# Weighting, summing and turning gathered expert rows on TensorE with diagonal matrices, and an earlier load of the next layer's first projection pieces

### Which function is being tuned?

```python
def moe(h, ...):
    scores = sigmoid(t @ w_router)
    ...                                   # best group, then the top 2 experts in it
    w = w / sum(w)                        # two weights for each token
    act = silu(gate) * up * combine[..., None]
    return einsum('tef,efd->td', act, w_down_l)

# each layer
z = h @ w_in[l]                           # h = modulated RMSNorm(x)
...
x = x + gate2 * moe(...)
# after the last layer
y = rms_norm(x, final_norm_g)
```

### What was edited?

Two diagonal matrices for each token tile (w_diag: the identity times the first and the second weight) are made by VectorE at the expert tile with index 2. For each 128x128 block TensorE multiplies both gathered rows by their diagonal matrices, accumulating in PSUM: the result is the weighted sum, turned. ScalarE's scaling and VectorE's blend are gone. The load of the next layer's first two w_in pieces is issued by SyncE at i = N_TILES - 2 rather than after the loop, and ScalarE's copies into whi move up, the first ahead of keep_y(N_TILES - 2), the second ahead of keep_y(N_TILES - 1).

```diff
--- before.py
+++ after.py
@@ -557,6 +557,8 @@
 
         y_ab = [at(f"y_ab{t}", [P, 2, D], (20 + 8 * t) * K if t < 4 else Z + 104 * K) for t in range(TT)]
         sq_e = [at(f"sq_e{i}", [P, KD, P], Z + (112 + 4 * i) * K) for i in range(2)]
+        w_diag = at("combine_diag", [P, TT, 2, P], RT + 2560)
+        assert 2560 + 4 * TT * 2 * P <= 2560 + 320 * 17
         nx_ld = [sem(f"w_in_next_loaded{i}") for i in range(2)]
         nx_hi, nx_lo = sem("w_in_next_hi"), sem("w_in_next_lo")
         e_sq, e_sum, e_var, e_std, e_rstd = (sem(x) for x in (
@@ -614,7 +616,7 @@
         x_th, x_hk, x_pt, x_sg, x_gt, x_ac, x_ta, x_ak, x_dn, x_y0, x_y1 = (sem(x) for x in (
             "h_sel_turned", "h_T_kept", "gate_up_part_done", "gate_sigmoid_x", "gate_gated", "act_ready", "act_turned",
             "act_T_kept", "down_ready", "y_sel_first_half", "y_sel_second_half"))
-        m_za, m_zb, m_zt = (sem(x) for x in ("y_a_scaled", "y_summed", "y_turned"))
+        m_zd, m_zt = (sem(x) for x in ("combine_diag_ready", "y_turned_and_summed"))
         x_step = sem("moe_residual")
 
 
@@ -1997,6 +1999,10 @@
                                 sp.wait_ge(x_pt, N_PARTS * i + c + 1)
                                 for q in range(N_LISTS if i == 0 else SP_LISTS):
                                     load_part(c, q, *ahead_of[q])
+                        if i == N_TILES - 2 and not last:
+                            w_in = a["w_in"][layer + 1].rearrange("(k p) n -> p k n", p=P)
+                            for c in range(2):
+                                sp.dma_start(raw[c][:, :, :], w_in[:, :, c * WC:(c + 1) * WC]).then_inc(nx_ld[c], 16)
                         if i + 2 < N_TILES:
                             nxt = [list_load(i + 2, q) for q in range(SP_LISTS)]
                         if i >= 1:
@@ -2009,10 +2015,6 @@
                             sp.wait_ge(x_y1, i)
                             store_y(i - 1, range(N_LISTS))
                         now, ahead_of = ahead_of, nxt
-                    if not last:
-                        w_in = a["w_in"][layer + 1].rearrange("(k p) n -> p k n", p=P)
-                        for c in range(2):
-                            sp.dma_start(raw[c][:, :, :], w_in[:, :, c * WC:(c + 1) * WC]).then_inc(nx_ld[c], 16)
                     if last:
                         sp.dma_start(fin_bc[:, :], a["final_norm_g"].partition_broadcast(P)).then_inc(f_g, 16)
                     sp.wait_ge(x_y0, N_TILES)
@@ -2153,27 +2155,25 @@
                             slots[1] = [list_load(1, q) for q in range(SP_LISTS, N_LISTS)]
                         if i + 2 < N_TILES:
                             slots[i + 2] = [list_load(i + 2, q) for q in range(SP_LISTS, N_LISTS)]
+                    def next_hi(c):
+
+                        act.wait_ge(x_pt, N_PARTS * N_TILES)
+                        act.wait_ge(nx_ld[c], 16)
+                        act.activation(whi[c][:, :, :], raw[c][:, :, :], ACT.Copy).then_inc(nx_hi, 1)
+
+                    if not last:
+                        next_hi(0)
                     keep_y(N_TILES - 2)
                     swap_down(N_TILES - 1)
                     keep_act(N_TILES - 1)
                     store_y(N_TILES - 2, range(N_LISTS))
+                    if not last:
+                        next_hi(1)
                     keep_y(N_TILES - 1)
                     store_y(N_TILES - 1, (0, 1))
 
                     if not last:
-                        for c in range(2):
-                            act.wait_ge(nx_ld[c], 16)
-                            act.activation(whi[c][:, :, :], raw[c][:, :, :], ACT.Copy).then_inc(nx_hi, 1)
-                    def scale_a(t):
-                        act.wait_ge(y_ld[t], 32)
-                        act.activation(y_ab[t][:, 0, :], y_ab[t][:, 0, :], ACT.Copy, scale=w_ab[:, 0, t:t + 1]).then_inc(m_za, 1)
-
-                    scale_a(0)
-                    if not last:
-                        scale_a(1)
                         for t in range(TT - 1):
-                            if t + 2 < TT:
-                                scale_a(t + 2)
                             if t >= 2:
                                 act.wait_ge(e_sum, t - 1)
                             squares_act(act, t)
@@ -2182,8 +2182,6 @@
                         std_act(act, 0, e_var)
                     else:
                         for s in range(TT + 3):
-                            if s + 1 < TT:
-                                scale_a(s + 1)
                             if 2 <= s < TT + 2:
                                 t = s - 2
                                 act.wait_ge(f_t, t + 1)
@@ -2374,6 +2372,9 @@
 
                     for i in range(N_TILES):
                         if i == 2:
+                            for s in range(2):
+                                dve.tensor_tensor(w_diag[:, :, s, :], ident[:, :].unsqueeze(1).to_broadcast([P, TT, P]),
+                                                  w_ab[:, s, :].unsqueeze(2).to_broadcast([P, TT, P]), ALU.mult).then_inc(m_zd, 1)
                             dve.wait_ge(k_s, 16 * 2 * TT)
                         if i >= 2:
                             keep_y(i - 2)
@@ -2387,10 +2388,6 @@
                             dve.tensor_tensor(wlo[c][:, :, :], raw[c][:, :, :], whi[c][:, :, :].bitcast(F32),
                                               ALU.subtract).then_inc(nx_lo, 1)
                     for t in range(TT + 4):
-                        if t < TT:
-                            dve.wait_ge(m_za, t + 1)
-                            dve.scalar_tensor_tensor(out=y_ab[t][:, 0, :], in0=y_ab[t][:, 1, :], scalar=w_ab[:, 1, t:t + 1],
-                                                     in1=y_ab[t][:, 0, :], op0=ALU.mult, op1=ALU.add).then_inc(m_zb, 1)
                         if last and 3 <= t < TT + 3:
                             dve.wait_ge(e_std, t - 2)
                             dve.reciprocal(f_rs[:, t - 3:t - 2], f_sd[:, t - 3:t - 2]).then_inc(e_rstd, 1)
@@ -2527,11 +2524,15 @@
                         mm.then_inc(f_t, 1)
 
                     for t in range(TT):
-                        pe.wait_ge(m_zb, t + 1)
+                        if t == 0:
+                            pe.wait_ge(m_zd, 2)
+                        pe.wait_ge(y_ld[t], 32)
                         if t >= 2:
                             pe.wait_ge(x_step, t - 1)
                         for f in range(KD):
-                            mm = pe.transpose(flat(t % 2)[:, f * P:(f + 1) * P], y_ab[t][:, 0, f * P:(f + 1) * P], ident[:, :])
+                            for s in range(2):
+                                mm = pe.matmul(flat(t % 2)[:, f * P:(f + 1) * P], y_ab[t][:, s, f * P:(f + 1) * P], w_diag[:, t, s, :],
+                                               start=(s == 0), stop=(s == 1))
                         mm.then_inc(m_zt, 1)
                         if last and t >= 1:
                             turn_x(t - 1)
```

### What did one profiled run look like?

The page is one execution under the profiler, slowest core; times in us unless marked ns, Lnnn a source line. Parts: engine busy times, 40 slices in busy tenths (PEclk is TensorE's granted clock), DMA queues, the critical chain, the costliest instruction groups (busy, mean ns, idle before and its releaser), DMA issues. The chain is left out here.

```text
span 1917.3 us, 34709 instructions
## 1 busy us (share of the span) xinstructions
PE 1719.5 (90%) x13363; PEld 1347.9 (70%) x13363; DVE 956.8 (50%) x1849; ACT 720.9 (38%) x1394; POOL 501.2 (26%) x268
## 2 busy tenths in 40 slices
PE   5999999989999997888679999789899999777993
PEld 4899866679999974222278998567899998622232
DVE  4285476785667434111283853766756662601114
ACT  4453365553343431111154434655543342211113
POOL 1303510055546402000111023400655562200004
PEclk8999999999999998999879999999999999899996
DMA  7512277833342418997452221000323232789855
GB/s 278 197 45 67 91 254 248 271 120 132 138 149 66 167 66 314 356 330 292 134 179 103 67 67 37 1 1 1 111 66 100 67 116 85 282 316 408 288 177 197
DMA packets 170648, 305.95 MB, mean 160 GB/s; under 512 B 12531, under 2 KB 123251, under 8 KB 169717
## 3 DMA queue, kind: packets, MB, share of 16 engines
q1 hardware_dynamic: 146352, 227.07, 34.2%
q10 hardware_dynamic: 18372, 55.69, 7.9%
q0 software_dynamic: 5760, 20.97, 2.9%
HBM read 517.87 MB, written 41.68 MB: 292 GB/s over the span
## 5 line engine op out<-in xcount | busy, mean ns | idle before, releaser
L2465 PE MATMUL psum<-xw,h_T 128*32 128x512 f32 x1792 | 209.6, 615 | 25.9 <-DMA xw<-w_expert 23.7
L182 PE MATMUL psum<-whi,h_hi 128*128 128x256 f32 x720 | 210.0, 292 | 0.5 <-ACT v_tok L1012 0.5
L818 POOL TENSOR_TENSOR wlo<-raw,whi 128x2048 fp32r<-128x2048 f32 x25 | 115.3, 4610 | 362.6 <-ACT whi L898 362.6
L182 PE MATMUL psum<-whi,h_lo 128*128 128x256 f32 x720 | 203.5, 283 | 0.0
L182 PE MATMUL psum<-wlo,h_hi 128*128 128x256 f32 x720 | 203.5, 283 | 0.0
L2465 PEld LDWEIGHTS psum<-xw,h_T 128*32 128x32 f32 x1792 | 55.6, 112 | 159.5 <-issue 120.3
L978 ACT ACTIVATE prob<-psum,small_stats 128x640 f32<-128x640 f32 (+1 forms) x160 | 112.1, 706 | 134.6 <-DVE small_stats L1381 134.4
L1381 DVE TENSOR_REDUCE small_stats<-psum 128x1 f32<-128x640 f32 (+1 forms) x160 | 107.2, 712 | 97.0 <-PE psum L1685 72.5
L2361 DVE TENSOR_TENSOR gated_x<-psum,sig_x 128x256 f32<-128x256 f32 x28 | 11.9, 425 | 271.3 <-ACT sig_x L2073 271.3
L182 PEld LDWEIGHTS psum<-whi,h_hi 128*128 128x128 f32 x720 | 137.5, 191 | 3.0 <-issue 1.8
L182 PEld LDWEIGHTS psum<-wlo,h_hi 128*128 128x128 f32 x720 | 137.9, 192 | 0.0
(11 more groups left out here) (375 smaller groups left out, 4097.4 us busy)
## 6 DMA issues: line engine op xcount, KB each, us to landing
xw<-w_expert SPq DMA_DIRECT2D x376, 512.0 KB
xw<-w_expert ACTq DMA_DIRECT2D x296, 512.0 KB
raw<-w_in SPq DMA_DIRECT2D x46, 1024.0 KB, 5.4
wm_rest<-w_mod SPq DMA_DIRECT2D x40, 1024.0 KB, 5.3
y_rows<-y_sel SPq DMA_DIRECT2D x100, 128.0 KB, 7.3
h_sel<-h_rows ACTq DMA_DIRECT2D x22, 512.0 KB, 7.5
wm<-w_mod SPq DMA_DIRECT2D x4, 2048.0 KB, 16.6
raw<-w_out SPq DMA_DIRECT2D x8, 1024.0 KB, 5.1
```

Source lines behind the costliest of these rows:

```text
L182: mm = pe.matmul(dst, st, mv[q], start=start and n == 0, stop=stop and n == 2)
L818: pool.tensor_tensor(wlo[i % 2][:, :, :], raw[i % 2][:, :, :], whi[i % 2][:, :, :].bitcast(F32), ALU.subtract).then_inc(w_lo, 1)
L2465: mm = pe.matmul(psum[list_rows(q), i % 2, :], hT[i % 2][:, kc, q, :], xw[q][c][:, k * 512:(k + 1) * 512], start=(kc == 0), stop=(kc == KD ...
```

### How fast was the old version?

| | us |
|---|---|
| median of 3 runs | 1915.39 |
| lowest, highest | 1914.45, 1916.06 |
| span of the profiled execution | 1917.3 |
| TensorE (PE) busy | 1719.5 (90%) |
| VectorE (DVE) busy | 956.8 (50%) |
| ScalarE (ACT) busy | 720.9 (38%) |
| GpSimd (POOL) busy | 501.2 (26%) |

### What happened to the run time?

New time over old: 1.0033, so close to no change.

| | before | after |
|---|---|---|
| median, us | 1914.78 (20 runs) | 1920.45 (20 runs) |
| lowest to highest, us | 1909.87 to 1917.94 | 1914.82 to 1928.05 |
| ratio, 95% interval | | 1.0033 (1.0023 to 1.0044) |
| span of the profiled execution, us | 1917.3 | 1924.0 |
| PE busy, us | 1719.5 | 1742.5 |

What follows compares the result with a forecast made beforehand. Every step of each layer's tail (store, gather, weight and sum, turn) was taken to set the time, as nothing else can run; 2.7 - 0.2 + 1.3 + 4 = 7.8 us, less some for clock, gave 1908 us, between 1904 and 1912.5.

Steps and rivals of the forecast that it cites:

- Step 1: Layer 0's end, last store to first gather: loading the next projection's 2 MB after tile 12 gives back 2.7 us.
- The 0.2 us put down for ScalarE's two moved copies: Last expert tiles of layer 0: the two ScalarE copies that move up cost about 0.2 us.
- Step 2: Both ends: 2.61 us of weighting falls away, 16 products take 1.95 us at full clock; layer 0 gains some 1.3 us.
- Step 3: Layer 1's end: ScalarE loses two scalings of 1.15 us, VectorE a blend of 1.28 us; gain about 4 us.
- The way to the other side: Both ends: TensorE at half clock becomes the limit, each ends some 5 us later, 1922 us; chance of slower 0.04.
- The sum: Whole kernel: 2.7 - 0.2 + 1.3 + 4 = 7.8 us gained, less some for a falling clock: 1908 us.

### Why was the prediction wrong?

Forecast was 1908 us, between 1904 and 1912.5, a gain of 7 us; measured was a loss of 0.33%, 1920.45 us against 1914.78. Two ends are spoken of here: that of layer 0, from the last store of the experts' outputs to layer 1's first ScalarE instruction, and that of layer 1, from the first gather to the end of the kernel.

The main cause: TensorE's float32 products in place of its float32 turns. One product of 128x128 is two instructions, one turn is one, so a token tile went from 8 turns (1.04 us at full clock) to 16 products = 32 instructions (3.74 us at full clock), and TensorE became what the tiles of both ends wait for. With the load early and the old end, layer 0 took 31.6 to 31.8 us from its first gather to layer 1's first instruction; with the products 37.7 to 38.1: about +6.3 us. In layer 1 the old end took 39.2 to 40.2 us, the products 40.7 to 41.5: about +1.5 us. With the product of the second row left out, the same stretches took 29.7 and 34.5 us, and the kernel 1906.24 us, where the kernel before took 1916.38 beside it: the products pace them.

- *Step 1, the stores land sooner when the next projection's 2 MB are asked for at tile 12: 2.7 us.* Right. The wait from the last store to the first gather fell from 6.69 to 3.90 us; with the load at its old place and the products in, it was 6.76. The load passed at 368 GB/s in a stretch where TensorE waited for no DMA. Put into the kernel before alone, the early load brought 0.22% (ratio 0.9978, 0.9962 to 0.9994). With it the stretch from the first gather to layer 1's first instruction was also 1.2 us shorter, which the forecast had not counted: in the kernel before VectorE's split of the loaded piece ran beside the gathers, one of which took 2.43 us in place of 0.95; how much of the 1.2 us that makes was not measured. The 0.2 us put down for ScalarE's two moved copies did not show: from the end of the last expert product to the last store it is 0.84 us in both profiles (944.66 to 945.50 before, 939.52 to 940.36 after).
- *Step 2, sixteen products cost what one row of sixteen operations showed, 1.95 us at full clock.* This is the step that failed: a cost read at half its size. That row was a sum of squares of one tile, 8 products, recorded as 16 instructions. The loop in the source runs 8 times for each tile, while the turns, also a loop of 8, were recorded as 8; the two counts side by side showed it. The right term was 3.74 us, 1.8 us more for each tile, and in the later tiles of layer 0 it lies on the path, since the sums of squares (1.95 us) share the engine: 5.36 us a tile, where in the kernel before VectorE's blend (1.28 us) and addition to x_T (2.15 us) had set 3.3 us a tile. So layer 0, from its first gather to layer 1's first instruction, did not gain 1.3 us but lost 5.0.
- *Step 3, ScalarE's and VectorE's freed time shortens layer 1's end by 4 us.* The freeing was real, and worth nothing once TensorE paced each tile at 4.45 us: ScalarE's squares, 14.4 us from the first to the last before (1894.75 to 1909.17), took 16.2 (1899.68 to 1915.85). With the second row's product left out the same squares took 12.2 us, so the mechanism was there; the products' price ate it, and layer 1's end grew by 1.3 us.
- *The way to the other side, TensorE at half clock through both ends, 1922 us.* The limit was named rightly, its reason not. In layer 0's end the clock was 0.64 in the first 5.9 us of products and 1.00 from then on, in layer 1's 0.59 in the first 6.3 us and 1.00 behind them. At full clock the products were already too long. That its 1922 us lies near the 1920.45 measured is luck: it asked for 5 us more in each end, and layer 1's grew by 1.3.
- *The sum.* By the traces the ends lose 5.0 + 1.3 - 2.8 = 3.5 us (2.7 in a second profile of the same kernel). The parts measured one by one by the kernel's time add to +0.26%, within the interval of the whole (0.23 to 0.44%), and over six kernels, from half of the products (-10.5 us) to the products alone (+8.6 us), the times follow the ends in order, 0.8 to 2.8 us above them. So the products explain the sign and most of the size. By this, 2.8 of the 6.3 us (4.4 to 8.4) are not explained by the ends. A candidate was seen: a stretch of layer 1's attention, untouched by the change, was 3.4 to 3.5 us longer at a lower clock in three of three profiles with all products in both layers, and 0 to 2.6 us longer in the others. That the products of layer 0 bring it on is not borne out: a kernel that runs the same instructions up to there, with the old end in layer 1 alone, had 1.0 us. Other untouched stretches differ as much from profile to profile, so this part stays open.

The Trainium skill, in "FP8 and Floating Point Precision", section "TensorE Precision Notes", says that true float32 takes four passes through the array. The records here show two instructions for each product, 3.74 us / 32 = 117 ns each; an estimate by that page, 4 x 128 columns at 2.4 GHz = 213 ns, stands beside 2 x 117 = 234 ns measured, so the trace agrees in size.

### What carries over to other kernels?

Before a row's price is used, divide its count by the loop that issues it: a float32 matmul is counted twice here, a float32 transpose once, and the price of a product must not be taken per record. Folding a scaling and an addition into a transpose by diagonal matrices makes one cheap pass into four (two operands, two instructions each). Here the scaling, the blend and the 8 turns were worth more than 16 instructions a tile, but not 32: with the early load and the second row's product left out the kernel took 1906.24 us, with the early load and the old end 1910.19, and with all products 0.33% more than the kernel before. Two ideas in one change should be priced and timed apart: the early load alone gave 0.22%, and the products alone cost 0.45%.

### What was not expected of the hardware?

- The clock rose sooner under the products than under the turns. In the first 6 us from the first turn on, the granted clock was 0.50 in all six ends with turns of the eight profiles; from the first product on it was 0.53 to 0.75 in all ten ends with products. Layer 0's end before, from the first turn on (columns as in the windows above):

```profile
962.03:968.70 6.67, 3.91 (x17) 3.11 (x17) 4.70 (x11) 3.24 (x3) 3.96 (x4) 0.50 0.95 354
968.70:974.96 6.26, 6.26 (x33) 6.26 (x33) 6.26 (x18) 4.09 (x4) 0.00 (x0) 0.55 0.25 100
```

  Turns and then sums ran for 13 us at 0.50 and 0.55, the second half without a gap; the products of the kernel after were at 1.00 after their first 5.9 us. The Trainium skill, "TensorE: Matmul & The Clock Gate", Part 4 (PE-mode transpose), says that transposes do not count as busy for the clock in the way that matmuls do. The traces are in line with that, but the turns also had gaps in the first half (3.91 us busy of 6.67), where the products had none, so no run here shows it by itself.
- The same attention code ran 0 to 3.5 us longer from profile to profile, with the clock at 0.78 or 1.00 over the same 15 us of work. An effect of 3 us in this kernel is therefore not read from one pair of spans, only from stretches cut at the same instructions.
- A gather on GpSimd that met VectorE's split of a loaded piece took longer: 2.43 us in the kernel before, 3.02 us with the products alone, where the gathers that met nothing took 0.93 to 0.97 us. In all eight profiles it ended 0.8 us behind the split, so it seems to wait for it; no run moved the split by itself.
